# A four-layer decoder trunk on eight cores: DMA transposes for blocks 6, 7 and 8 of each layer, and four weight chunks per layer issued in blocks 1 and 2

## The chip, the cores and the metric

The kernel runs on one Trainium2 chip, the same program on all 8 of its cores. Each core computes one prompt of the batch (2048 rows) and one eighth of the sample sequences (16 sequences of 8 rows, 128 rows together), and no core sends another anything. The metric is the device time in microseconds of the slowest core. A core has five engines that each work through their own list of instructions: TensorE (PE: matmuls, and PEld for its weight loads), VectorE (DVE), ScalarE (ACT), GpSimd (POOL) and SyncE (SP). They meet through semaphores only. DMAs are issued from SP and POOL here, and share 16 DMA engines.

## The reference

```python
def rms_norm(x, g):                       # in float32
    return x * rsqrt(mean(x * x) + EPS) * g

def even_layer(x, hist_a, hist_b, ...):   # layers 0 and 2
    h = rms_norm(x, pre_g)
    zb, zc, zh, ga, p, gb = split(h @ w_in, 6)          # 1024 -> 6 * 512
    ya = zb * conv3(zc * zh) * silu(ga)                  # short convolution
    yb = W_grp(mean_over_windows_2_4_8_16(p) - p) * scale * silu(gb)
    return x + rms_norm(concat(ya, yb) @ w_out, post_g)  # 1024 -> 1024

def odd_layer(x, hist_d, ...):            # layers 1 and 3
    h = rms_norm(x, pre_g)
    u, v, gc, za, zb, gd = split(h @ w_in, 6)
    yc = u * (tril(W_s) @ layer_norm(v) + b) * silu(gc)  # chunks of 128 rows
    yd = silu(layer_norm(conv31(za * sigmoid(zb)))) * silu(gd)
    return x + rms_norm(concat(yc, yd) @ w_out, post_g)
```

Each of the four layers is applied to the prompt rows and to the sample rows. The convolutions and the pooling need a short history of the rows before.

## The kernel before

A layer is worked off in 9 blocks, and the 36 blocks of the four layers follow one another as steps `si` 0 to 35. Blocks 0 to 3 and 5 to 8 (`b`) hold 256 prompt rows each, which is two row tiles of 128; block 4 holds the 128 sample rows, one tile. The order of the instructions on each engine is written out by hand: every engine's program is a loop over the steps that calls `even(st)` or `odd(st)`, and in it the work of three steps is interleaved. While step `st` is computed, the output projection and the residual of `st.prev` are finished and the input of `st.nx` is prepared. The block whose step prepares another is called its host here: block 5 is the host of block 6.

The input of a block is prepared so. SP loads the rows of x into `XT` several tiles ahead. ScalarE squares them (`pre_square`, L531), which gives the mean square, and uses `HB` as the place for the squares that nobody reads. GpSimd turns that into the reciprocal root (L1083, L1086). VectorE writes the normed rows as bf16 into `HB`, 128 rows by 1024 features per tile (`h_rows`, L751, signal `S.h`). The input projection needs the features on the partitions, so `HB` has to be transposed into `H` (two buffers, steps of even and odd number). TensorE does this in `h_turn` (L367): eight transposes of 128x128 per tile into the one PSUM tile `HT`. ScalarE copies `HT` to `H` in `h_evac` (L519, signal `S.hev`). The first matmul of the next block waits for `S.hev` of the last tile.

In an even layer TensorE's order in a block is: projections p, c, h, ga (128 matmuls, L317), output projection of the previous block (L350, 16 matmuls per row tile), `h_turn` of tile 0, projection b, `h_turn` of tile 1, projection gb, the small pooling mix (L391). In an odd layer it is: za, zb, gc (L317), v (L327), output projection of the previous block, the 31-tap convolution (L408, 128 matmuls on 32-column tiles), `h_turn` 0, projection u, the mean of the layer norm (L418), `h_turn` 1, projection gd, the variance (L428) and the spatial mix (L452). ScalarE squares each output tile of the previous block (`post_square`, L550) shortly before it comes to `h_evac`. In an odd layer its next piece is the bias of the convolution (`bias_d`, L570), after which VectorE makes the bf16 copy (L768) that the mean matmuls read.

The convolution reads its input in a shifted form: VectorE writes it to `XEB` (L954), and SP issues four DMAs from `XEB` to `BIG`, SBUF to SBUF (L1228), which copy it to other partitions. The convolution's matmuls wait for all four.

The weights of a layer are 8 chunks, six for the input projection and two for the output projection. GpSimd loads them from HBM with a cast from float32 to bf16 into a ring of 12 slots (`load_chunk`, L1074). `chunk0` is the first chunk of the layer, and `chunk0 + 8` to `chunk0 + 11` are the first four of the next one. A slot can be refilled once its last reader, in block 8 of the layer before, is through. Those first four are issued one each in blocks 2, 5, 6 and 7, and the other four of the next layer all in block 8. In `pool_program` the issue stands behind `post` (the reciprocal root for the output norm) and ahead of `ln_pow`, the power for the layer norm of the conv branch, of the same block.

Of the kernel before, what the change touches and what calls it, by code (L numbers as in the profile page):

```python
# [62 lines left out]
class Step:  # L63


    def __init__(self, si, l, b, kind, row0, n, q0):
        self.si, self.l, self.b, self.kind, self.row0, self.n, self.q0 = si, l, b, kind, row0, n, q0
        self.par, self.i = l % 2, l // 2
        self.nt = n // 128
        self.nseq, self.T = (16, 8) if kind == "s" else (1, n)  # L70
        self.head = kind == "p" and row0 == 0
        self.tail = kind == "p" and row0 + n == 2048
        self.begins, self.ends = b == 0, b == 8
        self.chunk0 = 8 * l
        self.E = 38 if kind == "s" else 31 + n
        self.RL = 608 if kind == "s" else 31 + n
        self.prev = None
        self.nx = None
        self.before = None
# [30 lines left out]
def emit(known):  # L110
# [48 lines left out]
    HB = sb("HB", [128, 2, 1024], BF16)  # L159
    H = sb("H", [128, 2, 8, 256], BF16)  # L160
# [131 lines left out]
    def pe_program(pe):  # L292
# [63 lines left out]

        def h_turn(st, ti):

            if st is None or ti >= st.nt:
                return  # L360
            pe.wait_ge(*S.h.at((st.si, ti)))
            if ti > 0:
                pe.wait_ge(*S.hev.at((st.si, ti - 1)))
            elif st.prev is not None:
                pe.wait_ge(*S.hev.at((st.prev.si, st.prev.nt - 1)))
            for k in range(8):
                ins = pe.transpose(out=HT[:, k, :], in_=HB[:, ti, k * 128:(k + 1) * 128], identity=IDB[:, :])  # L367
            ins.then_inc(*S.ht.up((st.si, ti)))
# [148 lines left out]
    def act_program(a):  # L517
# [3 lines left out]
        def pre_square(st):  # L521

            if st is None:
                return
            for ti in range(st.nt):
                q = st.q0 + ti
                a.wait_ge(*XIN[q % NX].at(q))
                if ti == 0 and st.prev is not None:
                    a.wait_ge(*S.ht.at((st.prev.si, st.prev.nt - 1)))
                    a.wait_ge(*S.rsp.at(st.prev.si))  # L530
                a.activation(out=HB[:, ti, :], in_=XT[:, q % NX, :], func=AF.Square, scale=1.0 / 32.0,  # L531
                             accum_out=MSP[:, ti:ti + 1]).then_inc(*S.msp.up((st.si, ti)))

        def post_square(st, ti):
# [13 lines left out]
            elif st.prev is not None:  # L548
                a.wait_ge(*S.mso.at((st.prev.si, st.prev.nt - 1)))
            a.activation(out=YSQ[:, :], in_=un(st, "out%d" % ti), func=AF.Square, scale=1.0 / 32.0,  # L550
                         accum_out=MSO[:, ti:ti + 1]).then_inc(*S.mso.up((st.si, ti)))

        def h_evac(st, ti):
            if st is None or ti >= st.nt:
                return
            a.wait_ge(*S.ht.at((st.si, ti)))
            if ti == 0 and st.si >= 2:
                two = steps[st.si - 2]
                a.wait_ge(*S.pp.at((two.si, "gb" if two.par == 0 else "gd")))
            copy(H[:, st.si % 2, :, ti * 128:(ti + 1) * 128], HT[:, :, :]).then_inc(*S.hev.up((st.si, ti)))  # L560
# [43 lines left out]
        def even(st):  # L604
# [31 lines left out]
            a.activation(out=g4(st, T2), in_=u4(st, "ga"), func=AF.Silu).then_inc(*S.ga.up(st.si))  # L636
            post_square(st.prev, 0)
            post_square(st.prev, 1)
            h_evac(st.nx, 0)
            h_evac(st.nx, 1)  # L640
            a.wait_ge(*S.pp.at((st.si, "gb")))
# [20 lines left out]
        def odd(st):  # L662
# [50 lines left out]
            else:  # L713
                post_square(st.prev, 0)
                post_square(st.prev, 1)
                if st.kind == "s":
                    gd_silu(st)
                    h_evac(st.nx, 0)
# [345 lines left out]
    def pool_program(p):  # L1064
# [76 lines left out]
        for st in steps:  # L1141
# [9 lines left out]
            if st.nx is None:  # L1151
                ln_pow(st)
            post(st.prev, 1)
            if st.b in (2, 5, 6, 7):
                load_chunk(st.chunk0 + 8 + (2, 5, 6, 7).index(st.b))
            if st.par == 1 and st.kind == "p" and st.nx is not None:
                ln_pow(st)
            if st.si == 11:
# [215 lines left out]
```

## Time and profile before

| | |
|---|---|
| median of three timed runs | 1191.93 us (1191.09 to 1192.53) |
| the profiled execution's own time | 1192.84 us |
| its span on the slowest core, from first to last instruction | 1191.8 us |
| the spans of all eight cores | 1185.7 to 1191.8 us |
| TensorE busy | 1102.1 us, 92% of the span |
| VectorE busy | 706.2 us, 59% |
| ScalarE busy | 476.7 us, 40% |
| GpSimd busy | 175.6 us, 15% |
| granted TensorE clock, mean of the slowest core | 0.979 of full speed |
| DMA traffic | 145.43 MB, mean 122 GB/s |

The rows further down come from one profiled execution, on the slowest core, and all their times are microseconds from the start of its span. Busy time counts instructions only, not waiting or issuing. A row of the order of time is a start, a duration, the engine, the line of the kernel, the operation, what is written from what is read, and how many instructions the row joins. In square brackets stands how long the engine was idle ahead of it, and what ended that. PEld rows are the weight loads of TensorE, which go ahead of the matmuls by about one load.

### The profile page before, as it was taken

To read this page: it belongs to the slowest core of one execution; us is meant where nothing else is said; L and a number is where in the kernel's file an instruction comes from. 1 tells how busy PE (TensorE), PEld (TensorE's weight loads), DVE (VectorE), ACT (ScalarE), POOL (GpSimd) and SP (SyncE) were. 2 spreads that over 40 slices of the span, in tenths; PEclk is the share of its full clock that TensorE was granted. 3 is DMA by queue.
4 is the path that set the end of the run, shared out by engine and by line. 5 is a ranking of instruction groups with operands and counts; after the bars stand their busy time and mean duration, and the time that the engine had idled before them with its cause. 6 is when DMAs were issued, how large, how long until landed. Compare 5 with 4: busy or idle time off the path is not lost.

```text
span 1191.8 us, 28137 instructions; the slowest of 8 cores (1185.7 to 1191.8 us)
## 1 busy us (share of the span) xinstructions
PE 1102.1 (92%) x11032; PEld 852.2 (72%) x11032; DVE 706.2 (59%) x1043; ACT 476.7 (40%) x765; POOL 175.6 (15%) x336
## 2 busy tenths in 40 slices
PE   3599989999899996999899999999999999699995
PEld 2477777777577775777677777777767787577782
DVE  3267876776455563555557777777645555455545
ACT  2144334443344352454434434344434445245433
POOL 2011121112111110111201113111211111011101
PEclk9699999999999998999999999999999999899998
DMA  9952644358934736555882153334894443734221
GB/s 163 179 135 80 137 142 85 76 111 151 219 88 118 175 89 175 114 111 120 174 162 90 72 133 119 83 83 108 129 231 124 127 119 95 177 85 111 77 43 71
DMA packets 71298, 145.43 MB, mean 122 GB/s; under 512 B 7264, under 2 KB 40928, under 8 KB 71136
## 3 DMA queue, kind: packets, MB, share of 16 engines
q1 hardware_dynamic: 37312, 108.83, 30.9%
q0 software_dynamic: 33856, 34.80, 21.8%
q8 instruction: 89, 1.46, 0.5%
q14 instruction: 41, 0.34, 0.1%
HBM read 115.57 MB, written 40.50 MB: 131 GB/s over the span
## 4 chain that ended last, share of the span: by engine, by line
PE 75%; DMA 8%; DVE 4%; issue 3%; SPq 3%; ACT 3%; POOL 2%; ACTq 0%; DVEq 0%; POOLq 0%
PE U L317 48%; PE U L350 14%; PE U L408 5%; PE U L327 3%; DMA RING<-w_in 3%; DMA BIG<-XEB 2%; PE HT L367 2%; SPq L1228 2%; DMA BIG<-sgu_ln_b 1%; DMA y_p<-XT 1%; ACT HB L531 1%; DMA XT<-xp 1%; PE ML L439 1%; DVE U L761 1%; PE U L391 1%
## 5 line engine op out<-in xcount | busy, mean ns | idle before, releaser
L317 PE MATMUL U<-H,RING 128*128 128x256 bf16 (+1 forms) x6336 | 685.3, 269 | 20.6 <-DMA RING<-w_in 7.5
L317 PEld LDWEIGHTS U<-H,RING 128*128 128x128 bf16 x6336 | 592.4, 99 | 91.5 <-issue 24.2
L350 PE MATMUL U<-RING,YB 128*128 128x512 bf16 x1056 | 233.9, 379 | 1.1 <-DVE YB L793 0.9
L350 PEld LDWEIGHTS U<-RING,YB 128*128 128x128 bf16 x1056 | 102.8, 98 | 123.0 <-issue 3.8
L761 DVE SCALAR_TENSOR_TENSOR U<-U,SM,GPOST 128x1024 f32<-128x1024 f32 x68 | 87.8, 1291 | 49.6 <-POOL SM L1097 49.2
L519 ACT ACTIVATE H<-HT 128x1024 bf16<-128x1024 bf16 x68 | 69.8, 1027 | 87.9 <-PE HT L367 87.9
L751 DVE SCALAR_TENSOR_TENSOR HB<-XT,SM,GPRE 128x1024 bf16<-128x1024 f32 x68 | 84.5, 1281 | 22.1 <-POOL SM L1086 16.0
L1083 POOL TENSOR_SCALAR SM<-SM 128x2 f32<-128x2 f32 (+1 forms) x36 | 8.5, 237 | 596.1 <-ACT HB L531 596.0
L550 ACT ACTIVATE T<-U 128x1024 bf16<-128x1024 f32 x68 | 69.5, 1022 | 66.3 <-PE U L350 60.7
L764 DVE TENSOR_TENSOR XT<-XT,U 128x1024 f32<-128x1024 f32 x68 | 83.1, 1222 | 7.1
L408 PE MATMUL U<-BIG,WP 128*32 128x256 bf16 (+1 forms) x2304 | 67.8, 280 | 18.6 <-DMA BIG<-XEB 17.6
L408 PEld LDWEIGHTS U<-BIG,WP 128*32 128x32 bf16 x2304 | 60.8, 102 | 27.7 <-issue 25.6
L531 ACT ACTIVATE HB<-XT 128x1024 bf16<-128x1024 f32 x68 | 70.9, 1045 | 19.5 <-DMA XT<-xp 9.8
L906 DVE SCALAR_TENSOR_TENSOR T<-BIG,PAR,T 128x256 f32<-128x256 f32 (+1 forms) x144 | 56.5, 464 | 28.6 <-ACT T L630 28.6
L367 PE MATMUL HT<-IDB,HB 128*128 128x128 bf16 x544 | 43.4, 224 | 30.2 <-DVE HB L751 27.3
L367 PEld LDWEIGHTS HT<-IDB,HB 128*128 128x128 bf16 x544 | 35.3, 100 | 40.1 <-issue 36.5
L327 PE MATMUL U<-RING,H 128*128 128x512 bf16 x272 | 61.6, 379 | 1.3 <-DVE T L960 1.3
L630 ACT ACTIVATE T<-BIG,PAR 128x256 f32<-128x256 f32 (+1 forms) x72 | 29.9, 485 | 78.7 <-DVE BIG L892 78.7
L672 ACT ACTIVATE T<-U 128x1024 f32<-128x1024 f32 (+1 forms) x18 | 17.6, 977 | 103.8 <-PE U L317 102.4
L954 DVE SCALAR_TENSOR_TENSOR XEB<-T,U 128x1024 bf16<-128x1024 f32 (+1 forms) x18 | 21.0, 1165 | 59.2 <-ACT T L672 59.2
L698 ACT ACTIVATE DVN<-U,SM 128x512 bf16<-128x512 f32 x32 | 23.2, 774 | 64.8 <-DVE SM L977 61.9
L570 ACT ACTIVATE BIG<-U,PAR 128x256 f32<-128x256 f32 (+1 forms) x72 | 27.4, 464 | 53.2 <-PE U L408 53.2
(95 smaller groups left out, 882.3 us busy)
## 6 DMA issues: line engine op xcount, KB each, us to landing
y_p<-XT SPq DMA_DIRECT2D x64, 512.0 KB, 3.7
RING<-w_in POOLq DMA_DIRECT2D x24, 1024.0 KB, 16.8
XT<-y_p SPq DMA_DIRECT2D x48, 512.0 KB, 5.3
BIG<-XEB SPq DMA_DIRECT2D x64, 287.0 KB, 5.2
XT<-xp SPq DMA_DIRECT2D x16, 512.0 KB, 5.6
RING<-w_out POOLq DMA_DIRECT2D x8, 1024.0 KB, 39.7
BIG<-XEB SPq DMA_DIRECT2D x8, 608.0 KB, 10.9
GPRE<-norm_pre SPq DMA_DIRECT2D x4, 512.0 KB, 8.2
```

What stands on the lines that cost most here:

```text
L317: ins = pe.matmul(u4(st, name)[:, g, :], lhsT=RING[:, slot(st, c), k, g * 128:(g + 1) * 128], rhs=H[:, st.si % 2, k, 0:st.n], start=(k == ...
L327: ins = pe.matmul(un(st, "v")[:, ti * 512:(ti + 1) * 512], lhsT=H[:, st.si % 2, k, ti * 128:(ti + 1) * 128], rhs=RING[:, slot(st, 3), k, : ...
L350: ins = pe.matmul(un(st, name)[:, hf * 512:(hf + 1) * 512], lhsT=y_in(st)[:, k, ti * 128:(ti + 1) * 128], rhs=RING[:, slot(st, 6 + hf), k, ...
L367: ins = pe.transpose(out=HT[:, k, :], in_=HB[:, ti, k * 128:(k + 1) * 128], identity=IDB[:, :])
L408: ins = pe.matmul(u4(st, "conv")[32 * j:32 * j + 32, J, :], lhsT=WP4[:, m_, q, :], rhs=rhs, start=(m_ == 0), stop=(m_ == 7), tile_position ...
L519: return a.activation(out=out, in_=in_, func=AF.Copy)
L531: a.activation(out=HB[:, ti, :], in_=XT[:, q % NX, :], func=AF.Square, scale=1.0 / 32.0, accum_out=MSP[:, ti:ti + 1]).then_inc(*S.msp.up(( ...
L550: a.activation(out=YSQ[:, :], in_=un(st, "out%d" % ti), func=AF.Square, scale=1.0 / 32.0, accum_out=MSO[:, ti:ti + 1]).then_inc(*S.mso.up( ...
L751: v.scalar_tensor_tensor(out=HB[:, ti, :], in0=XT[:, q % NX, :], scalar=RSP[:, ti:ti + 1], in1=GPRE[:, :], op0=ALU.mult, op1=ALU.mult).the ...
L761: v.scalar_tensor_tensor(out=o, in0=o, scalar=RSO[:, ti:ti + 1], in1=GPOST[:, :], op0=ALU.mult, op1=ALU.mult).then_inc(*S.og.up((st.si, ti)))
L764: v.tensor_tensor(out=x, in0=x, in1=o, op=ALU.add).then_inc(*S.xn.up((st.si, ti)))
L906: v.scalar_tensor_tensor(out=Y3[:, g], in0=SX[:, g, :, k:k + T], scalar=CAW[:, i, k, g:g + 1], in1=Y3[:, g], op0=ALU.mult, op1=ALU.add).th ...
```

## The change

For every block with number 6, 7 or 8 `h_turn` and `h_evac` return at once. Instead ScalarE calls `h_dma(st.nx)` in the host: it waits for the normed rows of each tile and issues one DMA transpose per tile, from `HB` straight into `H`, 128x1024 bf16 (256 KB). The call stands behind the second `post_square` in both kinds of layer, so in an odd layer it is ahead of `bias_d`. ScalarE's next write to `HB` (`pre_square`) now waits for the DMA instead of for TensorE's transposes. Blocks 0 to 5 are prepared as before. The other part of the change concerns GpSimd: chunks `chunk0 + 8` and `+ 9` are issued in block 1, `+ 10` and `+ 11` in block 2.

```diff
+        self.dma_turn = b in (6, 7, 8)
...
         def h_turn(st, ti):
 
-            if st is None or ti >= st.nt:
+            if st is None or ti >= st.nt or st.dma_turn:
                 return
...
                 if ti == 0 and st.prev is not None:
-                    a.wait_ge(*S.ht.at((st.prev.si, st.prev.nt - 1)))
+                    a.wait_ge(*(S.hev if st.prev.dma_turn else S.ht).at((st.prev.si, st.prev.nt - 1)))
...
+        def h_dma(st):
+
+            if st is None or not st.dma_turn:
+                return
+            two = steps[st.si - 2]
+            a.wait_ge(*S.pp.at((two.si, "gb" if two.par == 0 else "gd")))
+            for ti in range(st.nt):
+                a.wait_ge(*S.h.at((st.si, ti)))
+                a.dma_start_transpose(out=H[:, st.si % 2, :, ti * 128:(ti + 1) * 128], in_=HB[:, ti, :]).then_inc(
+                    *S.hev.up((st.si, ti), 16))
+
         def h_evac(st, ti):
-            if st is None or ti >= st.nt:
+            if st is None or ti >= st.nt or st.dma_turn:
                 return
...
             post_square(st.prev, 0)
             post_square(st.prev, 1)
+            h_dma(st.nx)
             h_evac(st.nx, 0)
...
                 post_square(st.prev, 0)
                 post_square(st.prev, 1)
+                h_dma(st.nx)
                 if st.kind == "s":
...
             post(st.prev, 1)
-            if st.b in (2, 5, 6, 7):
-                load_chunk(st.chunk0 + 8 + (2, 5, 6, 7).index(st.b))
+            if st.b in (1, 2):
+                load_chunk(st.chunk0 + 6 + 2 * st.b)
+                load_chunk(st.chunk0 + 7 + 2 * st.b)
             if st.par == 1 and st.kind == "p" and st.nx is not None:
                 ln_pow(st)
```

TensorE's order in layer 0, block 6, from the projections p to ga up to the mix, before (line numbers are those of the kernel before):

```order
L317 MATMUL U<-H,RING 128x256 x128
L350 MATMUL U<-RING,YB 128x512 x32
L367 MATMUL HT<-IDB,HB 128x128 x8
L317 MATMUL U<-H,RING 128x256 x32
L367 MATMUL HT<-IDB,HB 128x128 x8
L317 MATMUL U<-H,RING 128x256 x32
L391 MATMUL U<-DVN,PW 128x256 x4
```

The same block after (lines are one further down):

```order
L318 MATMUL U<-H,RING 128x256 x128
L351 MATMUL U<-RING,YB 128x512 x32
L318 MATMUL U<-H,RING 128x256 x64
L392 MATMUL U<-DVN,PW 128x256 x4
```

The two sets of eight transposes are gone, and the projections b and gb follow each other directly.

ScalarE's order in layer 1, block 5, from the squares of the output (L550) to those for the layer norm (L577), before:

```order
L550 ACTIVATE T,SM<-U 128x1024 [waits s_pp,s_rso,s_lnv,s_xe,s_mso]
L570 ACTIVATE BIG<-U,PAR 128x256 [waits s_pp,s_yd]
L570 ACTIVATE BIG<-U,PAR 128x256 x3
L519 ACTIVATE H<-HT 128x8x128 [waits s_ht,s_pp]
L519 ACTIVATE H<-HT 128x8x128 [waits s_ht]
L577 ACTIVATE T<-BIG 128x1024 [waits s_yc,s_mso]
```

and after:

```order
L551 ACTIVATE T,SM<-U 128x1024 [waits s_pp,s_rso,s_lnv,s_xe,s_mso]
L562 DMA_TRANSPOSE H<-HB 128x8x128 [waits s_pp,s_h]
L562 DMA_TRANSPOSE H<-HB 128x8x128 [waits s_h]
L582 ACTIVATE BIG<-U,PAR 128x256 [waits s_pp,s_yd]
L582 ACTIVATE BIG<-U,PAR 128x256 x3
L589 ACTIVATE T<-BIG 128x1024 [waits s_yc,s_mso]
```

The two copies behind the bias are gone and two DMA issues stand ahead of it.

## Rows read from the trace of the kernel before

**Rows 1.** The page: the chain that ended last, shares by engine.

```profile
PE 75%; DMA 8%; DVE 4%; issue 3%; SPq 3%; ACT 3%; POOL 2%; ACTq 0%; DVEq 0%; POOLq 0%
```

**Rows 2.** Order of time, layer 1, block 6: start, us, engine, line, work, idle before.

```profile
521.40 0.19 ACT L550 ACTIVATION_READ_ACCUMULATOR T<-U 128x1 f32 x1
...
523.72 0.45 PEld L367 LDWEIGHTS HT<-IDB,HB 128*128 128x128 bf16 x8 [0.21 <-issue]
...
523.96 1.57 ACT L570 ACTIVATE BIG<-U,PAR 128x256 f32<-128x256 f32 x4 [2.37 <-PE U L408]
...
525.68 0.69 DVE L768 CAST T<-BIG 128x1024 bf16<-128x1024 f32 x1
527.56 0.43 PEld L418 LDWEIGHTS ML<-T,MEANB 128*128 128x128 bf16 x4
...
532.64 1.35 PEld L317 LDWEIGHTS U<-H,RING 128*128 128x128 bf16 x13
```

**Rows 3.** Order of time, layer 0, block 6.

```profile
224.31 0.65 PEld L367 LDWEIGHTS HT<-IDB,HB 128*128 128x128 bf16 x8
...
225.87 0.19 ACT L550 ACTIVATION_READ_ACCUMULATOR T<-U 128x1 f32 x1
...
227.12 0.94 POOL L1074 DMA_DIRECT2D RING<-w_in  x1
227.23 3.08 SPq L1185 DMA_DIRECT2D y_p<-XT  x2
...
228.36 0.54 PEld L367 LDWEIGHTS HT<-IDB,HB 128*128 128x128 bf16 x8
...
232.73 0.86 PEld L317 LDWEIGHTS U<-H,RING 128*128 128x128 bf16 x8
```

**Rows 4.** Order of time, layer 0, block 5, behind the sample block.

```profile
193.79 2.48 DVE L751 SCALAR_TENSOR_TENSOR HB<-XT,SM,GPRE 128x1024 bf16<-128x1024 f32 x2 [0.28 <-POOL SM L1086]
...
195.30 0.46 PEld L367 LDWEIGHTS HT<-IDB,HB 128*128 128x128 bf16 x8 [1.96 <-issue]
195.33 0.61 PE L367 MATMUL HT<-IDB,HB 128*128 128x128 bf16 x8 [1.50 <-DVE HB L751]
...
203.54 1.52 PEld L317 LDWEIGHTS U<-H,RING 128*128 128x128 bf16 x14
```

**Rows 5.** Order of time, layer 1, block 5, ScalarE.

```profile
488.57 0.21 ACT L550 ACTIVATION_READ_ACCUMULATOR T<-U 128x1 f32 x1
489.97 1.57 ACT L570 ACTIVATE BIG<-U,PAR 128x256 f32<-128x256 f32 x4 [1.19 <-PE U L408]
```

**Rows 6.** DMA issues: what, count, KB each, median us from issue to landing.

```profile
RING<-w_in POOLq DMA_DIRECT2D x24, 1024.0 KB, 16.8
...
cd_n<-T SPq DMA_DIRECT2D x2, 256.0 KB, 10.2
...
v_s<-T SPq DMA_DIRECT2D x2, 256.0 KB, 2.0
```

**Rows 7.** Copies XEB to BIG, layer 1, blocks 0 (301) and 2 (375): waits, time, landings.

```profile
PE U L408 <- DMA BIG<-XEB: 17.6, 5, 5.9
...
301.04 2.60 SPq L1228 DMA_DIRECT2D BIG<-XEB  x4
...
315.21 1.05 PE L408 MATMUL U<-BIG,WP 128*32 128x256 bf16 x16 [2.98 <-DMA BIG<-XEB]
...
DMA to landing us min/median/max: 9.3/10.6/11.9
...
375.56 4.66 SPq L1228 DMA_DIRECT2D BIG<-XEB  x4
...
386.64 3.42 PEld L408 LDWEIGHTS U<-BIG,WP 128*32 128x32 bf16 x128 [0.42 <-issue]
...
389.21 0.95 POOL L1074 DMA_DIRECT2D RING<-w_in  x1
...
DMA to landing us min/median/max: 4.1/5.2/6.0
```

## The prediction

> **What bounds the kernel now.** I read the chain that ended last first [rows 1]: TensorE holds 75% of it, and no other engine more than 4%, though DMA has 8%. Then I read the order of time in three stretches, one for each kind of block that the change touches: a block of an odd layer [rows 2], a block of an even layer [rows 3], and the block that follows the sample block, where the output projection has one row tile instead of two [rows 4, 5]. In each the reader is to see that TensorE goes from one piece of work to the next with almost no gap, so what is taken off TensorE there shortens the block, as long as the operand of the next block is there in time. Last I read the DMA issues [rows 6] and the shifted copies XEB to BIG, on which the convolution of the odd layers waits [rows 7]: in the first block of layer 1, where four weight chunks are under way, the convolution stands 2.98 us for them; in the other blocks of 256 rows that I use here it doesn't stand.
>
> **Transposes taken off TensorE.** The change works on 12 hosts, blocks 5, 6 and 7 of four layers, each of which prepares the next block. 24 sets of eight transposes go (192 of 544), and 24 PSUM to SBUF copies on ScalarE, which does not bound these blocks, so the copies themselves give nothing. The price of a set on TensorE is the time of its weight loads. In an even host these take 0.65 and 0.54 us [rows 3], together 1.19. In an odd host the first takes 0.45, behind a gap of 0.21 that belongs to the change from 32-column tiles and stays [rows 2]; with about 0.5 for the second (as in rows 3) that is 0.9. In the host behind the sample block of an even layer (2 hosts) TensorE also stands 1.50 us for the normed rows, since the short output projection ends too soon [rows 4]. That stall goes too. With 0.46 for the first set's loads and 0.54 for the second (again rows 3) the most it can give is 2.5.
>
> **What takes their place.** ScalarE now issues two DMA transposes of 256 KB and TensorE waits for both at the start of the next block. The trace shows no DMA transpose, so issue and landing are bounded from copies. Issue: four copies on SP's queue take 4.66 us, 1.17 each [rows 7]; I take that. Landing: 2.0 us for a 256 KB copy from T to v_s and 10.2 for one of the same size that went behind others [rows 6]; the copies from SBUF to SBUF, 287 KB each and so the nearest, land in 4.1 to 6.0 with a median of 5.2, and in 10.6 under weight traffic [rows 7]. Four of those go at once and here only two, so I take 4.6, halfway from the fastest to the median. A gain is not possible beyond the sums above, as nothing else waits for the same data.
>
> An even host, blocks 6 and 7 (4 hosts): ScalarE ends the squares at 226.06, the second issue starts at 227.23 and lands at 231.83; TensorE began the next block at 232.73 [rows 3]. The block ends 0.9 earlier instead of 1.19: 4 x 0.9 = 3.6 us. The even host behind the samples (2): the second rows are ready at 196.27, landing at about 200.9 to 201.0, the next block began at 203.54 [rows 4]: the full 2.5, 5.0 us. An odd host, blocks 6 and 7 (4): squares end at 521.59, the last landing is at 527.4, against 532.64 minus 0.9 [rows 2], so the full 0.9: 3.6 us. There the issues stand ahead of the bias activation on ScalarE, and behind it wait the bf16 copy on VectorE, then the mean matmuls on TensorE. Two issues end at 523.93 and the bias began at 523.96, so it isn't late. The odd host behind the samples (2) is tighter: squares end at 488.78, and the bias began at 489.97 and now begins at 491.1 [rows 5]; I let this eat half and count 0.4 each, 0.8 us. Gain in all: 3.6 + 5.0 + 3.6 + 0.8 = 13.0 us.
>
> A rule of the Trainium skill speaks against this term. By its page "VectorE: DVE Perf Modes", section "The three transpose paths", a 128x128 bf16 transpose costs 390 ns on TensorE and 1309 ns by DMA; each of ours is eight such squares, an estimate of 10.5 us if they went one after the other. Its page "Advanced Engine Details and Errata", section "X-Bar Transpose (TRN2)", has transposing DMAs as fast as plain ones. By the second the sum above stands, by the first it turns into the last rival below; no row here shows either.
>
> **The weight chunks moved.** Chunks 8 to 11 of a layer (the next layer's first four) were issued one each in blocks 2, 5, 6, 7 and now two each in blocks 1 and 2; layer 3 has none. One lands in 16.8 us [rows 6] and they share one queue, so two take about 34 us, as long as a block. GpSimd's own work behind the issues is the power for the conv branch, some 10 us later in the block, against one more issue of 0.94 [rows 3]: hidden. The next layer needs the chunks six blocks later: hidden. In the even layers the x loads run several blocks ahead: I cost them at nothing, and if that cover failed it would be a wait of the squares for XT.
>
> In layer 1 there is something that isn't hidden. A block there lasts 33.99 us (from bias to bias, 489.97 to 523.96 [rows 5, 2]). Block 2 issued its chunk at 389.21 [rows 7], block 1 now issues two 34 us ahead of that, so chunks are under way from 355 to 389 and from 389 to 423. Before, the copies XEB to BIG of block 2 (375.56) met an idle weight queue and TensorE took them up at 386.64, which is 11.08 us later. Under chunks the same step took 315.21 - 301.04 = 14.17 us [rows 7]. Applied to block 2: 375.56 + 14.17 = 389.73, a stall of 3.1 us on TensorE. Block 3 has the same pattern one block later, so 2 x 3.1 = 6.2 us. The bounds: nothing, if the chunks are through in time or the copies are served first, and 5.9 each, the longest such wait in the trace [rows 7], 11.8 together. I keep 3.1, which is the same copies under the same load.
>
> **The sum.** 13.0 - 6.2 = 6.8 us off the profiled execution's 1192.84 (its span is 1191.8) gives 1186.0. That execution lies 0.9 above the median of the runs, 1191.93, so the forecast is **1185.1 us**. With the landing at 4.1 to 5.2 and the stall at 2 to 4 each, the likeliest case alone is 1180 to 1189.
>
> **The rivals.**
> Copies not held up. The weight queue gives way or ends in time, and only the transposes count: 1192.84 - 13.0 - 0.9 = 1178.9. For it: a copy has the other half of the DMA engines; against it: the 2.98 stall [rows 7].
> Wash. Landing near 5.8, or stalls of the copies near 6 each. The hosts of even layers change by 6 us for each us of landing (4 + 2 hosts), so from 5.2 (gain 1.2 + 4.0 + 4.4 - 6.2 = 3.4) to 5.8 everything is given back: 1192.
> Late landing, the one on the other side. Its place is the first matmul of the blocks 6, 7, 8, and it decides from 5.8 us up. At 8 us: even hosts 2.5 late (4 times), 0.8 behind the samples (2), odd hosts, where the next block begins 8.68 behind the bias (523.96 to 532.64 [rows 2]), still gain 4.4: 10.0 + 1.5 - 4.4 + 6.2 = 13.3, so 1205. At 10.6, the copies' landing under load: 20.4 + 6.7 + 2.9 + 3.8 + 6.2 = 40.0, so 1232. For it: the two stores of y start at 227.23, just beside the second transpose [rows 3]; against it: the chunk that was issued at 227.12 is gone.
> ScalarE held by the issue. If an issue occupies its queue for 3 us, the bias of the odd hosts starts at 527.59 instead of 523.96; the bf16 copy ends at 526.37 and TensorE takes it at 527.56, so 1.2 of the 3.6 are free, and after the second set's 0.5 a host loses 1.9, six times 11.6. Even hosts lose 0.93 four times and keep 0.7 twice: 3.7 - 1.5. With 6.2 that is 20.0: 1212. It decides from about 2 us per issue.
> One behind the other. The two transposes don't overlap and each takes 10.6 us; the second lands 21.2 after the first issue: 14.5 x 4 + 12.9 x 2 + 10.2 x 4 + 11.3 x 2 + 6.2, 153 in all, 1345. The first rule cited above would give nearly this time, since 21.0 is twice its 10.5.
>
> **How the numbers follow.** Chances: forecast 0.47, copies not held up 0.13, wash 0.10, late landing 0.14, ScalarE held 0.12, one behind the other 0.04. A measurement of this kernel tells a change from none at about 0.2%, that is 2.4 us. Faster: 0.47 + 0.13, less a little for forecasts that end near 1189, 0.58. Same: 0.11. Slower: 0.31. The range goes from 1177, just below the case with no stall and short landings, to 1212, which takes in ScalarE held and the lower half of late landing; about 0.15 stays outside.
>
> **What would show it.** Right: no row HT in blocks 5 to 7; the transposes land in 4 to 5 us; odd hosts' blocks are 0.9 shorter; TensorE waits for BIG in blocks 2 and 3 of layer 1 by about 3 us each and nowhere else anew. Wrong in the landing: TensorE's first matmul of blocks 6 to 8 waits for a DMA on H. Wrong in the issue: ScalarE's bias starts late and the mean matmuls wait for the bf16 copy. Wrong in the copies: landings near 5 us in layer 1's blocks 2 and 3.

## The result, and the profile after

The changed kernel takes 1176.99 us (median of the runs timed at first), beside 1192.84 us of the kernel before on the same chip. The ratio is 0.9867, interval 0.9852 to 0.9883: about 16 us faster. A second series gave 1173.38 beside 1191.25, ratio 0.9848 (0.9826 to 0.987). The forecast was 6.8 us faster, 1185.1. The sign was right, the size was less than half of what came, and 1176.99 lies just below the range. In some executions of every kernel half of the cores run at a lower granted clock: the ratios leave these executions out, and for e5 to e8 further down, where cores 0 to 3 were in that state nearly always, only cores 4 to 7 are compared.

The page of the changed kernel (span 1175.6 us, core 7), the parts that answer to [rows 1] and to the chunks and landings of [rows 6]. A line of part 1 gives busy us, share and instructions; of part 3, packets, MB and share of 16 engines; of part 4, shares of the chain.

```profile
PE 1091.2 (93%) x10840; PEld 842.3 (72%) x10840; DVE 706.7 (60%) x1043; ACT 453.2 (39%) x741; POOL 175.4 (15%) x336
...
q0 software_dynamic: 33856, 34.80, 21.8%
q10 hardware_dynamic: 25344, 6.29, 3.5%
q8 instruction: 87, 1.43, 0.5%
...
PE 71%; DMA 12%; DVE 5%; ACT 3%; issue 3%; SPq 3%; POOL 2%; ACTq 1%; DVEq 0%; POOLq 0%
```

TensorE's busy time fell from 1102.1 to 1091.2, 10.9 us. That alone is less than the gain, so some idle time went too. q10 carries the new transposes; q0 carries the weight chunks; q8 carries instructions, 87 packets in the whole span.

The one line that issues the transposes, with its waiters and landings:

```profile
L562 ACTq DMA_TRANSPOSE H<-HB x24: 1231/1282/2271, 193.2 to 1109.7; - x24
...
  PE U L318: 1.4, 1
...
DMA to landing us min/median/max: 3.1/3.4/6.5
```

An issue holds ScalarE's queue for 1.28 us (1.17 assumed); the landing is 3.4 in the median (4.6 assumed), and TensorE waited for a transpose once, 1.4 us.

Layer 0, block 6, the same stretch as [rows 3], in order of time:

```profile
219.82 7.08 PEld L318 LDWEIGHTS U<-H,RING 128*128 128x128 bf16 x64
...
220.46 1.02 ACT L551 ACTIVATE T<-U 128x1024 bf16<-128x1024 f32 x1 [2.34 <-PE U L351]
220.61 1.23 ACTq L562 DMA_TRANSPOSE H<-HB  x1
221.38 0.19 ACT L551 ACTIVATION_READ_ACCUMULATOR T<-U 128x1 f32 x1
...
221.93 1.29 ACTq L562 DMA_TRANSPOSE H<-HB  x1
222.72 3.10 SPq L1200 DMA_DIRECT2D y_p<-XT  x2
...
226.91 0.42 PEld L392 LDWEIGHTS U<-DVN,PW 128*128 128x128 bf16 x4
227.35 4.68 PEld L318 LDWEIGHTS U<-H,RING 128*128 128x128 bf16 x43
```

The projections b and gb run as one piece of 64, and the next block's projection starts at 227.35, right behind the mix. The first issue went out at 220.61, while ScalarE was still working on the second set of squares (220.46 to 221.57): the issue is work of ScalarE's queue (ACTq) and here did not wait for the end of the instruction ahead of it. The prediction had it start behind the squares.

To see where the 16 us come from I cut the trace of every core at the first matmul of each block's mix (the pooling mix in even layers, the spatial mix in odd ones) and compare the intervals. They are means of the eight cores in us; "L1 b3" is the interval that ends at the mix of layer 1, block 3. Intervals not shown differ by at most 0.15.

| interval | before | after | difference |
|---|---|---|---|
| L0 b6, b7; L2 b6 (even host) | 29.20 | 28.30 | -0.89 each |
| L2 b7 (even host) | 29.20 | 29.91 | +0.71 |
| L0 b5; L2 b5 (even host behind the samples) | 27.44; 27.43 | 24.89; 24.90 | -2.54; -2.53 |
| L1 b6, b7; L3 b6, b7 (odd host) | 33.99 | 33.09 | -0.9 each |
| L1 b5; L3 b5 (odd host behind the samples) | 32.88; 34.35 | 32.59; 32.61 | -0.29; -1.74 |
| L1 b2; L1 b3; L1 b4; L2 b2 | 33.99; 33.54; 31.83; 29.20 | 34.10; 34.88; 31.50; 29.43 | +0.12; +1.34; -0.33; +0.23 |
| L1 b0; L3 b0 | 39.98; 38.49 | 36.46; 36.67 | -3.51; -1.82 |
| L1 b8 | 38.63 | 35.68 | -2.95 |

All intervals together give -19.5 us in the mean core. The slowest core gained 16.2 in span (1191.8 to 1175.6), since the cores spread more after (1161.2 to 1175.6) than before (1185.7 to 1191.8). The first five lines are the transposes, 12.6 us in all where the forecast had 13.0. The sixth is what the moved chunks cost, +1.4 in all. Layer 1's blocks 2 and 3, where the forecast had 6.2, take 1.5 of it. The +0.23 of layer 2's block 2 is one core, the slowest: ScalarE's squares waited for the rows of x, and TensorE then stood 1.70 us. That is the cover in the even layers that the prediction costed at nothing:

```profile
672.73 1.06 ACT L532 ACTIVATE HB<-XT 128x1024 bf16<-128x1024 f32 x1 [3.73 <-DMA XT<-y_p]
```

The last two lines, -8.3, are in blocks where the forecast had nothing.

Each column is one execution, and the one of the kernel before was a long one: its mean core took 1189.0 us, where 20 and 15 executions of the same kernel in two later series have 1187.4 and 1186.4 on average. About 2 of the 19.5 us come from this. Layer 3's block 5 shows it: e4 and e12, which transpose there as before, have it 1.2 us shorter as well, so most of its -1.74 is no gain of the change. Layer 3's block 0 goes from 35.7 to 41.1 us over the cores of before, and its -1.82 is not clear of that spread.

The copies XEB to BIG in layer 1's blocks 2 and 3, which answer to [rows 7]:

```profile
367.69 2.75 SPq L1243 DMA_DIRECT2D BIG<-XEB  x4
...
379.49 3.70 PE L409 MATMUL U<-BIG,WP 128*32 128x256 bf16 x128 [0.65 <-DMA BIG<-XEB]
...
402.40 3.92 SPq L1243 DMA_DIRECT2D BIG<-XEB  x4
...
415.42 3.70 PE L409 MATMUL U<-BIG,WP 128*32 128x256 bf16 x128 [1.87 <-DMA BIG<-XEB]
```

The copies are indeed held up by the chunks, from issue to use 11.8 and 13.0 us. But TensorE needs them late in the block, and stands 0.65 and 1.87 us, not 3.1 each.

### The profile page after: what moved, and what is told of

Read it like the earlier page. It is cut to its first block, busy times and chain, and to the rows that moved or that the text cites. A ratio compares the mean times of both kernels' runs of the same rounds, so it can differ in the third digit from the quotient of the medians.

```text
span 1175.6 us, 27705 instructions; the slowest of 8 cores (1161.2 to 1175.6 us)
## 1 busy us (share of the span) xinstructions
PE 1091.2 (93%) x10840; PEld 842.3 (72%) x10840; DVE 706.7 (60%) x1043; ACT 453.2 (39%) x741; POOL 175.4 (15%) x336
## 4 chain that ended last, share of the span: by engine, by line
PE 71%; DMA 12%; DVE 5%; ACT 3%; issue 3%; SPq 3%; POOL 2%; ACTq 1%; DVEq 0%; POOLq 0%
PE U L318 46%; PE U L351 13%; DMA BIG<-XEB 5%; PE U L409 5%; DMA RING<-w_in 3%; PE U L328 3%; SPq L1243 2%; DMA y_p<-XT 1%; PE HT L368 1%; DMA XT<-y_p 1%; DVE U L775 1%; ACT HB L532 1%; DMA XT<-xp 1%; PE ML L440 1%; DVE XT L778 1%
## 5 line engine op out<-in xcount | busy, mean ns | idle before, releaser
L409 PE MATMUL U<-BIG,WP 128*32 128x256 bf16 (+1 forms) x2304 | 70.0, 285 | 21.4 <-DMA BIG<-XEB 20.4
L520 ACT ACTIVATE H<-HT 128x1024 bf16<-128x1024 bf16 x44 | 45.2, 1027 | 51.5 <-PE HT L368 51.5
L368 PE MATMUL HT<-IDB,HB 128*128 128x128 bf16 x352 | 28.7, 228 | 29.3 <-DVE HB L765 28.0
L368 PEld LDWEIGHTS HT<-IDB,HB 128*128 128x128 bf16 x352 | 23.2, 102 | 35.9 <-issue 33.9
## 6 DMA issues: line engine op xcount, KB each, us to landing
BIG<-XEB SPq DMA_DIRECT2D x8, 608.0 KB, 10.9
```

What stands on the lines that cost most here:

```text
L409: ins = pe.matmul(u4(st, "conv")[32 * j:32 * j + 32, J, :], lhsT=WP4[:, m_, q, :], rhs=rhs, start=(m_ == 0), stop=(m_ == 7), tile_position ...
L520: return a.activation(out=out, in_=in_, func=AF.Copy)
```

## Where the unforeseen 8 us were

Two stalls of the kernel before are gone. Core 4 of before shows both, on TensorE, at the start of layer 1 and in the last block of that layer (start, us, engine, line, work, idle before):

```profile
315.21 5.21 PE L408 MATMUL U<-BIG,WP 128*32 128x256 bf16 x128 [2.98 <-DMA BIG<-XEB]
320.36 0.45 PE L367 MATMUL HT<-IDB,HB 128*128 128x128 bf16 x5
322.52 0.33 PE L367 MATMUL HT<-IDB,HB 128*128 128x128 bf16 x3 [1.71 <-issue]
...
593.85 0.38 PE L317 MATMUL U<-H,RING 128*128 128x256 bf16 x2 [0.47 <-DVE XT L764]
597.43 4.79 PE L317 MATMUL U<-H,RING 128*128 128x256 bf16 x27 [3.20 <-issue]
```

A set of eight transposes breaks in the middle, between its fifth and sixth, with nothing that it could wait for; a projection breaks after its second matmul. "issue" is time for which the profile shows no wait. In the order of TensorE's records (matmuls, weight loads and the semaphore instructions of its queue, 22,839 in before) the breaks come at the same place on every core where they appear: number 5051 in all eight cores (1.0 to 3.9 us), number 11195 in seven (1.4 to 3.2) and more weakly in the eighth (0.95). Where a core's trace lacks some records the counts are 5042 and 11178. The two are 6144 apart, 24 times 256. After, both are absent in all eight cores. The theory that I tested has three parts. TensorE's instructions come in pieces of 256 by DMA: q8 has 89 packets before and 87 after, and 22,839 and 22,407 records are 89.2 and 87.5 times 256. The convolution, called spatial product in the expectations, is made of short matmuls and uses up 256 instructions in 3.7 us. When that falls just ahead of a piece's end while weight chunks load, the next piece comes late. The change removes instructions, so it shifts the pieces against the program.

The DMA records bear out the first part. A packet of q8 has 16,384 bytes, 64 for each of 256 instructions. In all 16 breaks of before, TensorE goes on 1.0 to 1.5 us after such a packet has ended, and in those of the other runs 1.1 to 1.7 us.

An idle stretch can cost more than its length. The windows of before, core 4, give the granted clock, first around the wait for BIG at 315.21, then behind the break at 597.43 (columns: us, PE busy and count, PEclk, DMA share, GB/s):

```profile
313.00:315.20 2.20, 0.00 (x0) 0.94 1.21 235
315.20:317.00 1.80, 1.78 (x36) 0.50 1.23 159
317.00:319.00 2.00, 2.00 (x56) 0.66 0.98 111
319.00:321.00 2.00, 1.81 (x57) 1.00 1.14 177
...
597.40:599.00 1.60, 1.57 (x12) 0.77 1.17 289
599.00:601.00 2.00, 2.00 (x11) 0.50 1.11 292
```

Behind both idle stretches the clock stands at 0.50 of full speed, 1.2 GHz instead of 2.4, for about 3 us. Behind the wait for BIG the same 128 matmuls then take 5.2 to 5.35 us instead of 3.70, so such a stall can cost 1.6 us more. In layer 1's first block that happened on 4 of 8 cores before, on 3 after and on none in the second series. Behind the break at 11195 the clock fell on four cores of before, which lost 1.7 to 1.8 us more than the break itself; the other four lost 0.2. Behind the break at 5051 it fell on two of eight, and not on core 4.

## Experiments

Times are medians, each with the kernel before on the same chip. For e5 to e8 cores 4 to 7 are compared with cores 4 to 7 of the others, and no time or ratio is given. The last column is one profiled execution of each run against the one of the kernel before.

| run | what it is | us | before | ratio (interval) | mean of cores against before |
|---|---|---|---|---|---|
| e1 | transposes only | 1194.65 | 1192.46 | 1.0009 (0.9992 to 1.0026) | -8.8 |
| e2 | chunks only | 1192.08 | 1192.46 | 0.9996 (0.9977 to 1.0015) | -4.1 |
| e3 | changed, chunks in blocks 1, 2, 3, 4 | 1180.58 | 1192.46 | 0.9908 (0.9893 to 0.9922) | -12.1 |
| e4 | before, chunks in 2, 4, 5, 6 | 1196.84 | 1192.46 | 1.0045 (1.0032 to 1.0058) | +6.7 |
| e5 | changed, 54 products added | | | | -18.6 (cores 4 to 7; changed: -19.6) |
| e6 | changed, 108 products added | | | | -11.9 (cores 4 to 7) |
| e7 | changed, chunks in 1, 1, 2, 3 | | | | -19.0 (cores 4 to 7) |
| e8 | changed, block 5 by DMA too | | | | -4.5 (cores 4 to 7) |
| e10 | changed kernel again | 1173.38 | 1191.25 | 0.9848 (0.9826 to 0.987) | -20.5 |
| e11 | e7 again | 1172.78 | 1191.25 | 0.9839 (0.9815 to 0.9862) | -20.4 |
| e12 | before, 54 products added | 1191.35 | 1191.25 | 0.9999 (0.9984 to 1.0015) | -1.9 |
| e13 | e7 with 20 products added | 1172.57 | 1191.25 | 0.9845 (0.9819 to 0.9871) | -20.7 |

Over all the executions behind a ratio, with the kernel before on the same chip, the mean core differs by -6.2 us (e1), -2.6 (e2), -11.0 (e3), +4.6 (e4), -17.9 (e10), -18.1 (e11), 0.0 (e12) and -19.2 (e13). Where this and the last column disagree, these are the better numbers.

### The halves: e1 and e2

e1 is the changed kernel with the line of the chunks as before, e2 the kernel before with the new one:

```diff
-            if st.b in (2, 5, 6, 7):
-                load_chunk(st.chunk0 + 8 + (2, 5, 6, 7).index(st.b))
+            if st.b in (1, 2):
+                load_chunk(st.chunk0 + 6 + 2 * st.b)
+                load_chunk(st.chunk0 + 7 + 2 * st.b)
```

> The change with its second part undone: DMA transposes for blocks 6, 7, 8, chunks issued in blocks 2, 5, 6, 7 as before. Theory A (the layer ends became faster because no chunk is under way when block 8 issues its four): the gain is that of the transposes alone, about 11 us, and less by what the chunks of blocks 5 to 7 do to the landings (a chunk is now beside each pair of transposes, so landings of 5 to 7 us instead of 3.4, and the even hosts give back up to 1 to 3 us each); block 0 of layers 1 and 3 and block 8 of layer 1 stay as long as before (39.8, 38.5 and 38.4 us from mix to mix, medians of the cores). Theory B (layer ends faster because TensorE has fewer instructions to fetch): block 8 of layer 1 falls to about 35.7 here too.

> The second part of the change alone: two chunks each in blocks 1 and 2, TensorE transposes everywhere. Theory A: block 0 of layers 1 and 3 and block 8 of layer 1 are faster by about 3.5, 1.8 and 3 us as in the changed kernel, against up to 1.5 us lost in blocks 2 and 3 of layer 1 for the copies XEB to BIG, so about 5 to 7 us faster than before. Theory B: these blocks stay as they were and the kernel is 1 to 2 us slower than before. The prediction's own step (3.1 us lost in each of two blocks, nothing gained) would give 6 us slower.

Each half alone leaves the time where it was, and together they give 16 to 18 us. The reason for e1 is in its transposes, which now share the time with a chunk. The line of e1 that issues them, core 4, and TensorE's worst wait for one:

```profile
L562 ACTq DMA_TRANSPOSE H<-HB x24: 1246/1296/2277, 195.9 to 1125.8; - x24
...
  PE U L318: 14.7, 6
...
DMA to landing us min/median/max: 3.3/4.5/17.4
...
542.12 6.50 PE L318 MATMUL U<-H,RING 128*128 128x256 bf16 x32 [7.61 <-DMA H<-HB]
```

Taken over the packets in the DMA records of e1, the pair of transposes in layer 1's host 6 spans 3.8 to 4.1 us where next to no chunk is beside it (cores 1, 3, 5, 7), 7.1 to 8.3 where 249 to 284 KB of one are (cores 0, 2, 6), and 16.8 us on core 4, with the whole 1024 KB. More of SP's traffic lay beside the slower pairs too, 188 KB to 1.6 MB against none, so the chunk's share in the delay isn't separated. By intervals, layer 0's block 8 became 3.1 us longer and layer 2's block 7 3.6 us longer in the mean of the cores, and different cores are hit in different blocks: the spans go from 1169.4 to 1190.0. The slowest core sets the time, so the gain of the mean core is nothing at the end. The move of the chunks is what makes the transposes pay. That is the "late landing" rival, true for the half and not for the whole.

Of the two theories in the expectations, layer 1's block 8 decides. It fell to 35.68 us on all eight cores of e1, where the chunks lie as before, and stayed at 38.78 in e2, where they are moved. So its gain comes with the instructions that are gone (theory B), and theory A missed there. Layer 1's block 0 has a share of both: it fell by 2.7 us in e1 and by 2.0 in e2. In e2 TensorE's program is that of before, and the break at 5051 is still there on three cores (1.5 to 2.0 us) but 0.2 us or nothing on the other five. Its mean went from 2.2 to 0.7 us, which is most of the 2.0. So the number tells where a break can come, and the loads under way how long it is.

### Other places for the chunks: e3 and e4

```diff
# e3, in the changed kernel
+            if st.b in (1, 2, 3, 4):
+                load_chunk(st.chunk0 + 8 + (1, 2, 3, 4).index(st.b))
# e4, in the kernel before
+            if st.b in (2, 4, 5, 6):
+                load_chunk(st.chunk0 + 8 + (2, 4, 5, 6).index(st.b))
```

> The changed kernel with the four chunks one each in blocks 1, 2, 3, 4. Each is then through before the next block's copies XEB to BIG, and the queue is empty before the transposes of block 5's step. Theory A: the 1.1 to 1.3 us of block 3 of layer 1 come back, the rest stays, so 1 to 2 us faster than the changed kernel, ratio 0.985 to 0.987 to before. If two chunks back to back cost nothing by themselves, no difference.

> The kernel before with only the last two chunks moved: blocks 2, 4, 5, 6 instead of 2, 5, 6, 7, so that the queue is empty in block 7 and no chunk lies ahead of block 8's four. Theory A: the full gain of the layer ends, 5 to 8 us faster than before. Theory B, or a cause in blocks 1 and 2: no difference to before.

Neither came out as expected. Both have a chunk in block 4, the sample block, and both pay in the same interval: layer 1's block 5 is 6.1 and 7.3 us longer. The copies XEB to BIG of block 5 are not what is held up, as they land in 3.9 to 5.7 us with the chunk and without. The wait is for a load of the layer norm's parameters, which also goes into `BIG`. Core 5 of e3, its issue, VectorE's wait and TensorE's wait behind it:

```profile
457.81 0.42 SPq L1257 DMA_DIRECT2D BIG<-sgu_ln_b  x1
...
465.30 0.69 DVE L1033 TENSOR_TENSOR T<-T,BIG 128x512 f32<-128x512 f32 x1 [7.25 <-DMA BIG<-sgu_ln_b]
...
468.42 0.25 PE L429 MATMUL ML<-MEANB,T 128*128 128x1 bf16 x4 [4.33 <-ACT T L589]
```

VectorE stands 6.2 to 9.5 us there on every core of e3 and e4 (2.4 to 4.9 before and after), and TensorE 3.2 to 6.6 (2.0 at most). Without this loss e3 would stand about where the changed kernel does. e3 has no wait in layer 1's block 3 (interval +0.0), so that one belongs to the second chunk in block 2. e4 also asked whether an empty weight queue at block 8 is what shortens the next layer's first block. With no chunk issued in block 7, L1 b0 stayed (+0.06) and L3 b0 gave 0.8; e2 gave 2.0 and 2.8. So an empty queue from block 7 on isn't enough; whether one from block 3 on is, these runs don't settle.

### The fixed instruction number: e5 and e6, then e12

```diff
         def even(st):
+            if st.si == 1:
+                for _ in range(54):
+                    pe.matmul(ML[:, 256:257], lhsT=MEANB[:, :], rhs=MEANB[:, 0:1], start=True, stop=True)
```

One such product is two instructions, so 54 of them put back the 108 (96 matmuls and loads, 12 semaphore instructions) that the change takes out ahead of layer 1's first block, and 108 of them the 216 ahead of layer 1's last. They cost 1.35 and 2.78 us in their block. The products' result is never read.

> The changed kernel with 54 one-column matmuls (into an unused column of ML, nobody reads them) at the start of step 1, which puts TensorE's instruction count ahead of layer 1's first convolution back to what it was before the change (108 instructions more). Theory C (TensorE stands for its own instructions: the convolution runs through 256 of them in 3.7 us, and where a boundary of 256 falls just behind it while four chunks are loading, the next ones aren't there): the gap of 1.5 to 3.9 us at TensorE's instruction 5051, inside a set of transposes, is back in most cores, and block 0 of layer 1 is 1 to 2.5 us longer than in the changed kernel; block 8 of layer 1 stays at 35.7, as the count there is still 108 short. Rival (the gaps left because of the DMAs, moved chunks or transposes): no gap, nothing but about 3 us for the 54 matmuls in block 1 of layer 0.

> The same with 108 matmuls, 216 instructions, which restores the count at block 8 of layer 1. Theory C: the gap at instruction 11195 is back, 1 to 3 us, and block 8 of layer 1 is at 37 to 40 us instead of 35.7, while block 0 of layer 1, now 108 beyond the old count, need not show the one at 5051. Rival: block 8 of layer 1 stays at 35.7.

In e5 the break at number 5051 was back in all of cores 4 to 7 (1.9 to 2.7 us), in the same set of eight transposes between the fifth and the sixth; 11195 stayed free. L1 b0 went back from 36.12 to 38.95 us (39.77 before; cores 4 to 7). In e6, 5051 was free and 11195 was back in all four (1.0 to 1.8 us), and L1 b8 went from 35.68 to 38.11 (39.46 before). A new break came at 8379, which is 11195 less 11 times 256, on two of the four (2.4 and 1.1 us). Core 4 of e5:

```profile
312.26 0.45 PE L368 MATMUL HT<-IDB,HB 128*128 128x128 bf16 x5
315.41 0.33 PE L368 MATMUL HT<-IDB,HB 128*128 128x128 bf16 x3 [2.69 <-issue]
```

The sharper test is to leave the change out and add only the work, since by the theory it must make parts of the kernel before faster:

> The kernel before, with 54 small products (one column each, result never read) put ahead of the first even block; nothing else is changed, and they cost 1.35 us by the run that had them in the changed kernel. Theory of the fixed instruction index (TensorE fetches its instructions in pieces of 256; a piece that must come while the last block's four chunks load and while it runs through the short instructions of the spatial product comes late): the 108 added instructions move both late pieces, so the gaps at index 5051 (1.0 to 3.9 us) and at index 11195 (0.95 to 3.2 us) are gone in all cores, layer 1's first block is 2 to 3 us shorter and its last block 2 to 3 us, and the kernel becomes 2 to 4 us faster in spite of the added work, ratio 0.9965 to 0.9985. Rival (the gaps come from the load that stands beside them, whatever the index): both gaps stay at their places in the program, and the kernel becomes 1.3 us slower, ratio 1.001.

Both breaks of before went away on all eight cores. L1 b0 fell by 2.45 us and L1 b8 by 2.96, to 35.67, to 0.01 us what the changed kernel has. The chip did what the theory says at both places. The time didn't follow: 0.9999. A third break appeared, at the start of layer 3, where before has none. Core 1 of e12, layer 3's first block and layer 1's last:

```profile
879.20 3.71 PE L411 MATMUL U<-BIG,WP 128*32 128x256 bf16 x128 [2.70 <-DMA BIG<-XEB]
882.84 0.45 PE L367 MATMUL HT<-IDB,HB 128*128 128x128 bf16 x5
887.13 0.33 PE L367 MATMUL HT<-IDB,HB 128*128 128x128 bf16 x3 [3.84 <-issue]
...
590.07 0.62 PE L367 MATMUL HT<-IDB,HB 128*128 128x128 bf16 x8
591.16 3.65 PE L317 MATMUL U<-H,RING 128*128 128x256 bf16 x32 [0.47 <-DVE XT L767]
```

Its number is 16571, that is 11195 plus 21 times 256: the same boundary again, and again in the transposes right behind a convolution. It was over 1 us on five cores (1.2 to 3.8), and L3 b0 is 2.3 us longer. With the 1.35 us of the products nothing is left: over all executions the mean core is 0.0 us from before, and the slowest is too. I had looked for the old breaks' new places at two layers and not at the third.

### The wait in layer 2's block 7, and a layout for the chunks: e7, e11, e13

```diff
# e7 and e11, in the changed kernel
-            if st.b in (1, 2):
-                load_chunk(st.chunk0 + 6 + 2 * st.b)
-                load_chunk(st.chunk0 + 7 + 2 * st.b)
+            if st.b in (1, 2, 3):
+                for c in {1: (0, 1), 2: (2,), 3: (3,)}[st.b]:
+                    load_chunk(st.chunk0 + 8 + c)
```

e13 is this with 20 of the products of e5.

> The changed kernel with the chunks two in block 1, one in block 2, one in block 3. Block 3's copies XEB to BIG then meet an idle queue, block 3's own chunk is through before those of block 4. From the table of blocks: 1.3 us less in block 3 of layer 1, block 5 stays short (a chunk in block 4 had cost 6 to 7 us there), so 1 to 2 us faster than the changed kernel, ratio 0.985 to 0.987 to the kernel before. Rival (only the number of bytes in the queue counts): no difference.

> The changed kernel itself, run beside the next three as their yardstick. If its gain of about 16 us is its own and not that of one chip, the ratio to the kernel before comes out between 0.985 and 0.989 once more; TensorE shows no gap over 1 us inside the transposes behind layer 1's first spatial product and none inside the u projection of its last block.

> The changed kernel with its chunks issued in blocks 1, 1, 2 and 3 instead of 1, 1, 2 and 2. Theory (a second chunk in block 2 holds up layer 1's copies of block 3): layer 1's block 3 loses its 1.4 us of waiting and nothing else moves, so 1.0 to 1.5 us faster than the changed kernel, ratio to the kernel before 0.985 or less. Rival (the chunk that now loads during block 3 costs as much at a later block, or the slowest core doesn't pay that wait): within 0.5 us of the changed kernel.

> Chunks in blocks 1, 1, 2, 3, DMA transposes for 6, 7, 8, and 20 of the small products ahead of the first even block (0.5 us). The 40 instructions move the fetch that falls 3 us into the transposes beside layer 2's block 6 (with it they take 5.5 to 7.0 us of DMA time, in the run with 54 products and no fetch 4.5 to 5.6) to before their start. Theory (fetch and transposes hold each other up there): the wait for H in front of layer 2's block 7 (1.0 to 1.4 us in most cores) goes, layer 2's block 7 goes from +0.7 to about -0.7 us against before, and the kernel is 0.5 to 1.0 us faster than with the same chunks alone. Rival (the transposes come late there because of the y stores alone): the wait stays and the kernel is 0.5 us slower by the products.

With chunks in 1, 1, 2, 3 the wait of L1 b3 is gone in every core (+1.34 becomes 0.00, in e7 and e11), as foreseen, and nothing is added in block 4. The whole isn't measurably faster, as the rival in the expectation had it: 1172.78 beside 1173.38, and -18.1 beside -17.9 in the mean core. What the cores lose or win at L1 b0 and L3 b0 from one execution to the next (L3 b0 goes from 35.5 to 40.5 us over e11's cores) is as large as the 1.3 us.

Layer 2's block 6 is the one host where the transposes came late in the changed kernel, and the wait stands at the start of block 7. Its row on core 7, and that of e13 on core 5:

```profile
791.07 4.20 PE L318 MATMUL U<-H,RING 128*128 128x256 bf16 x37 [1.41 <-DMA H<-HB]
```

```profile
786.56 0.60 PE L395 MATMUL U<-DVN,PW 128*128 128x256 bf16 x4
787.02 8.24 PE L318 MATMUL U<-H,RING 128*128 128x256 bf16 x74
```

In the DMA records of the changed kernel, e10 and e11 a packet of q8 falls 1.8 to 3.6 us into this pair of transposes on all 24 cores, beside 576 KB or more of SP's queue, and the pair spans 5.5 to 7.9 us. In e13 the products move that packet ahead of the pair; the SP traffic is nearly the same (512 to 576 KB), and the pair spans 4.4 to 5.35 us on all eight cores. L2 b7 goes from +1.09 (e11) to -0.79, no core has the wait over 1 us. So the rival of that run is out: the stores of y alone do not make this pair late. The time of e13, 1172.57, is again that of e11: of the 1.9 us that it wins here it pays 0.5 for the products, and the rest is below what was resolved (the ratios' intervals are 0.0047 and 0.0052 wide).

### One more block by DMA: e8

```diff
-        self.dma_turn = b in (6, 7, 8)
+        self.dma_turn = b in (5, 6, 7, 8)
```

> The changed kernel with DMA transposes for block 5 too (its host is the sample block). Between 2 and 5 us more gain if a host gains as the others do, since TensorE waits there for normed rows (0.9) in even layers and for the H copy (1.1 to 1.7) in odd ones; none or a loss in the odd layers if the transposes go beside the large copies XEB to BIG of the sample block, for which TensorE stands 5 us already.

The host of block 5 is the sample block, whose copies XEB to BIG are 608 KB each. On cores 4 to 7, L1 b4 and b5 became 3.4 and 4.4 us longer, L3 b4 and b5 2.2 and 3.4. The waits of e8 (us, times, longest) on core 6, the slowest of cores 4 to 7:

```profile
PE U L409 <- DMA BIG<-XEB: 28.0, 4, 12.1
PE U L318 <- DMA H<-HB: 7.3, 3, 3.2
```

Its transposes land in up to 19.5 us. That is a transpose beside other large transfers once more, and here both lose.

## Why the prediction was right or wrong

- *Price of a set of transposes on TensorE.* Right. An even host gave 0.89 (0.9 by the sum), an odd host 0.9 (0.9), the even host behind the samples 2.54 (2.5). The odd host behind the samples gave 0.3 and 1.7 (0.4), but most of the 1.7 is the one execution of before. Together, with the late pair below, 12.6 (13.0).
- *Landing.* Assumed 4.6, measured 3.4 in the median: alone a pair spans 2.8 us over its packets, beside the stores of y 4.5 to 4.8. Cover was enough in 11 of 12 hosts. The missed one is L2's host 6: the block after it has +0.7 instead of -0.9, and an instruction packet falls among the transposes. The landing behind copies "under weight traffic" that the rival used did occur, in e1.
- *Rules on DMA transposes.* This trace sides with "Advanced Engine Details and Errata" of the Trainium skill, section "X-Bar Transpose (TRN2)": 256 KB transposed land in 3.4 us, between the plain copies' 2.0 and 4.1. The 10.5 us estimated from the 1309 ns of "VectorE: DVE Perf Modes" of the Trainium skill, section "The three transpose paths", did not show, and the two transposes of a pair do overlap; the 1345 rival is out. The 390 ns that the same section has for a square on TensorE did not show either: eight take 0.61 us [rows 4].
- *Issue on ScalarE.* Assumed 1.17, measured 1.28. No host has a late bias: that rival is out. One issue took 2.27.
- *Copies held up by chunks.* The mechanism was right, the term was mis-sized: 6.2 foreseen, 1.5 measured in the two blocks (+0.12, +1.34). I took the step from copy to convolution, 14.17 us, from layer 1's first block, where four chunks had been issued at once, and applied it to blocks where at most two are in the queue; it measured 11.8 and 13.0. This was 4.7 of the 9 us (slowest core) to 13 us (mean core) missing.
- *"A gain is not possible beyond the sums above, as nothing else waits for the same data", and the moved chunks "hidden" for the next layer.* These are the steps that failed most. The sum had no term for blocks 0 and 8, and they gave 8.3 us in the mean core. Transposes that are gone are also instructions that are gone. Layer 1's block 8 gained 2.95 by that alone: it is the break at 11195 with the half clock behind it (e1 has 35.68 with the chunks as before, e6 and e12 turn it on and off). Of L1 b0's 3.51, 2.4 to 2.8 are the break at 5051 (e1, e5 and e12). The moved chunks weaken that same break (e2: 2.0 us), so the two shares overlap. L3 b0 had no break before; e2's 2.8 us there come with the chunks' move by a way that stays open, and the changed kernel's 1.8 is within the spread. In the rows read for the prediction I saw the 2.98 us wait for BIG and passed over the 1.71 us with "issue" two rows further.
- *Squares waiting for XT in the even layers*, costed at nothing. It was nothing on seven cores and 1.9 us on the slowest, in layer 2's block 2.
- *Chunks and transposes as separate terms.* The sum added them. The chunk "that was issued at 227.12 is gone" stood in one clause against late landing, and it was in fact what the gain of the transposes hung on: with the chunks left where they were the slowest core gains nothing (e1).
- *The rival "copies not held up"*, 1178.9, came nearest, though not for its own reason: the copies were held up, and the layer ends paid for more.

## What to carry to other kernels

Read the few gaps in TensorE that the profile labels "issue" in the middle of one group, compare their instruction numbers over cores, and look whether an instruction packet ends just ahead of where TensorE goes on. If they agree, adding or removing instructions anywhere ahead moves them, and a part of any measured gain may be only that. Before charging a move to two independent parts, ask whether the second clears the way of the first, and time each alone. A DMA transpose of operands is cheap where nothing large shares its 5 us, and unsafe beside a 1 MB load, where what counts is the slowest core, not the mean.

## What the runs showed of the hardware

TensorE stands 1 to 4 us at places that lie whole multiples of 256 instructions apart. The steady ones come behind a burst of short matmuls (256 instructions in 3.7 us) under weight loading: numbers 5051, 11195 and 16571. Rarer ones came at 8379 (e6), 10939 (e8, one core) and 19387 (e13, one core), and these numbers too differ from the others by multiples of 256. That the number decides where is shown by e1, e5, e6 and e12; that the loads decide how long is shown by e2. Each break ends 1.0 to 1.7 us after a packet of q8, 16,384 bytes, has ended. Why some packets start late was not traced further.

Behind such a stall the granted clock can be 0.50 for about 3 us.

A single instruction packet among two transposes goes with 1 to 2 us more for the pair (4.4 to 5.35 us without it in e13, 5.5 to 7.9 with it).
